# Eight units of the output projection moved into latent attention, with five banks left to attention's loop and other orders in the norm behind it

## The diff under test

It does five things.

1. `project_unit` is the output projection of one unit, now callable from both stages. Units 0 to 7, those that read the RWKV half, are multiplied in `stage_attention`: two ahead of the loop, one in each of its five turns, one behind it. Banks 0 to 2 hold their sums, so attention's loop gets banks 3 to 7: scores in two banks in turn (was three), turned weights in one (was two).
2. SyncE loads units 19 to 26 in `stage_attention`, as slots 0 to 7 come free, ahead of its wait for `y_made` and unit 15.
3. In `stage_attention` the first query products and their copies go ahead of the group norm's variance.
4. In `stage_ffn` the mixing gate's rows come after unit 10, the MLP gate's after the last unit, and VectorE multiplies the latter only after the residual. A root of a constant at the stage's start makes ScalarE load its table for roots there.
5. The up product of group 0 waits for the pieces of h that each unit reads, where it waited for all of h and for the halo. The halo's mask is waited for ahead of the halo's products, and ScalarE's half of h waits for its own transposes alone.

```
+def project_unit(pe, m, k, y):
+    wait_stream(pe, m, k)
+    w, bank = m["stream"][k % SLOTS], m["bank"]
+    for c in range(4):
+        pe.matmul(bank[c // 2][c % 2 * CH:(c % 2 + 1) * CH, :], y[:, HALO:NT_OWN], w[:, c * T:(c + 1) * T],
+                  start=k == 0, stop=k == KD - 1)
+    for c in range(4):
+        mm = pe.matmul(bank[2][c * QT:(c + 1) * QT, :], y[:, 0:QT], w[:, c * T:(c + 1) * T], start=k == 0,
+                       stop=k == KD - 1)
+    mm.then_inc(m["used"], 1)
...
 stage_attention
-        QN, QR, SWQ, QA, SCORE, PT, OUT, Y = (3, 4), (5, 1), (3, 4), (5, 1, 6, 7), (0, 2, 3), (4, 5), (6, 7), (1, 0)
+        QN, QR, SWQ, QA, SCORE, PT, OUT, Y = (3, 4), (5, 1), (3, 4), (5, 1, 6, 7), (3, 4), 5, (6, 7), (3, 4)
...
             sp.wait_ge(s["qa_made"], 4)
             load_stream(sp, m, d, AT_WK)
+            for n in range(SLOTS, SLOTS + NPAIR):
+                sp.wait_ge(m["used"], n - SLOTS + 1)
+                load_stream(sp, m, d, n)
             sp.wait_ge(s["y_made"], 2)
             load_stream(sp, m, d, AT_WV)
...
             scores(0)
             scores(1)
+            pe.wait_ge(s["gn_scaled"], 5)
+            for k in range(2):
+                project_unit(pe, m, k, y[:, k, :])
             for i in range(TILES):
                 pe.wait_ge(s["prob"], i + 1)
-                if i >= 2:
-                    pe.wait_ge(s["pt"], i - 1)
+                if i:
+                    pe.wait_ge(s["pt"], i)
...
                 if i + 2 < TILES:
                     scores(i + 2)
+                project_unit(pe, m, i + 2, y[:, i + 2, :])
                 pe.wait_ge(s["pt"], i + 1)
...
+            project_unit(pe, m, NPAIR - 1, y[:, NPAIR - 1, :])
             pe.wait_ge(s["ol"], TILES)
...
 stage_ffn
-            for k in range(KD):
+            for k in range(NPAIR, KD):
+                project_unit(pe, m, k, m["y_mla"][:, k - NPAIR, :])
-                if k == 2:
+                if k == NPAIR + 2:
                     mod_rows(2 * KD, ROWS_M, ROWS_MH)
-                if k == 5:
-                    mod_rows(5 * KD, ROWS_F, None)
...
+            mod_rows(5 * KD, ROWS_F, None)
             pe.wait_ge(s["gate_m"], 3)
-            pe.wait_ge(s["gate_f"], 2)
             pe.wait_ge(s["sq"], 3)
...
-                    if g == 0:
-                        if i == 0:
-                            pe.wait_ge(s["root2"], 1)
-                            pe.wait_ge(s["masked"], 1)
-                            pe.wait_ge(s["h2"], KD)
+                    if g == 0 and i < UPU // 2:
+                        pe.wait_ge(s["h2"], 2 * i + 2)
+                    elif g == 0:
+                        pe.wait_ge(s["h2_late"], 2 * i + 2 - KD // 2)
...
+            act.activation(stat[:, 15:16], m["eps"][:, 0:1], ACT.Sqrt)
-            act.wait_ge(s["used"], KD)
+            act.wait_ge(m["used"], KD)
```

More of the change, by code:

```diff
@@ L1514, in _ @@
               .then_inc(s["swapped_k"], 1)
-            for n in range(2):
-                pe.wait_ge(s["gn_sq"], n + 1)
-                pe.matmul(gn_bank(n), con(m, "heads"), dev_sq[:, GN[n], :], start=True,
-                          stop=True).then_inc(s["gn_var"], 1)
             pe.wait_ge(m["loaded_q"], 16)
@@ L1527, in _ @@
                 mm.then_inc(s["qn_made"], 1)
+            for n in range(2):
+                pe.wait_ge(s["gn_sq"], n + 1)
+                pe.matmul(gn_bank(n), con(m, "heads"), dev_sq[:, GN[n], :], start=True,
+                          stop=True).then_inc(s["gn_var"], 1)
             for b in range(2):
@@ L1617, in _ @@
                 act.activation(dev_sq[:, GN[n], :], dev[:, GN[n], :], ACT.Square).then_inc(s["gn_sq"], 1)
+            for b in range(2):
+                act.wait_ge(s["qn_made"], b + 1)
+                act.activation(qn[:, GROUP[b], :], heads(bank[QN[b]]), ACT.Copy).then_inc(s["qn"], 1)
             for n in range(2):
@@ L1621, in _ @@
                                scale=1.0 / CH).then_inc(s["gn_root"], 1)
-            for b in range(2):
-                act.wait_ge(s["qn_made"], b + 1)
-                act.activation(qn[:, GROUP[b], :], heads(bank[QN[b]]), ACT.Copy).then_inc(s["qn"], 1)
             for b in range(2):
@@ L1659, in _ @@
                     act.wait_ge(s["out"], i - 1)
-                dst, src = (ap.rearrange("p (c n) -> p c n", n=P)[:, :, 0:w] for ap in (pt[i % 2], bank[PT[i % 2]]))
+                dst, src = (ap.rearrange("p (c n) -> p c n", n=P)[:, :, 0:w] for ap in (pt[i % 2], bank[PT]))
                 act.activation(dst, src, ACT.Copy).then_inc(s["pt"], 1)
@@ L1806, in _ @@
         def _(sp):
-            for n in range(AT_REST, UNITS):
+            for n in (*range(AT_REST, SLOTS), *range(SLOTS + NPAIR, UNITS)):
                 if n >= SLOTS:
-                    sp.wait_ge(s["used"], n - SLOTS + 1)
+                    sp.wait_ge(m["used"], n - SLOTS + 1)
                 load_stream(sp, m, d, n)
@@ L1836, in mod_rows @@
                 mm.then_inc(s["rows"], 1)
-            for k in range(KD):
-                wait_stream(pe, k)
-                own_rows(k, y(k)[:, HALO:N], k == 0, k == KD - 1)
-                for c in range(4):
-                    mm = pe.matmul(bank[2][QUARTER[c], :], y(k)[:, 0:QT], unit(k)[:, cols(c)], start=k == 0,
-                                   stop=k == KD - 1)
-                mm.then_inc(s["used"], 1)
-                if k == 2:
+            for k in range(NPAIR, KD):
+                project_unit(pe, m, k, m["y_mla"][:, k - NPAIR, :])
+                if k == NPAIR + 2:
                     mod_rows(2 * KD, ROWS_M, ROWS_MH)
-                if k == 5:
-                    mod_rows(5 * KD, ROWS_F, None)
             def over_tokens(of, banks, halo):
@@ L1904, in _ @@
                                       stop=i == UPU - 1 and par == 1)
+                    if g == 0 and i == 0:
+                        pe.wait_ge(s["masked"], 1)
                     for c in range(4):
@@ L2003, in _ @@
             dve.tensor_tensor(gmh[:], bank[ROWS_MH][:], gmh[:], ALU.mult).then_inc(s["gate_m"], 1)
-            dve.wait_ge(s["rows"], 2)
-            for n in range(2):
-                dve.tensor_tensor(gf[:, cols(n)], bank[ROWS_F + n][:], gf[:, cols(n)], ALU.mult).then_inc(s["gate_f"], 1)
             c0 = 3 * KD
@@ L2022, in _ @@
                                          op1=ALU.add).then_inc(s["x1"], 1)
+            dve.wait_ge(s["rows"], 2)
+            for n in range(2):
+                dve.tensor_tensor(gf[:, cols(n)], bank[ROWS_F + n][:], gf[:, cols(n)], ALU.mult).then_inc(s["gate_f"], 1)
             inverse("2", 2)
```

42 lines of the change are left out of this document (20 added, 22 removed).

## The computation

```
h = rms_norm(x, g_pre_mix) * (1 + scale_m) + shift_m
p = h @ w_in
y_rwkv = rwkv7_mixer(p[..., :RWKV_COLS], ...)        # 1024 features
y_mla  = mla_mixer(p[..., RWKV_COLS:], positions, ...)  # 1024 features
o = concatenate([y_rwkv, y_mla]) @ w_out             # 2048 x 2048
x = x + gate_m * rms_norm(o, g_post_mix)
h = rms_norm(x, g_pre_ffn) * (1 + scale_f) + shift_f
u = h @ w_ffn_up                                     # 2048 x 11264, then a causal conv of width 3
o = (gelu(conv(u)[gate]) * conv(u)[val]) @ w_ffn_down   # 5632 x 2048
x = x + gate_f * rms_norm(o, g_post_ffn)
```

## Baseline

| | before |
|---|---|
| median of 3 runs | 1147.77 us (1144.44 to 1150.68) |
| profiled execution, own time | 1144.78 us |
| its span (core 5, the slowest) | 1143.0 us |
| spans of the 8 cores | 1137.1 to 1143.0 us |
| TensorE busy | 1022.6 us (89%) |
| VectorE, ScalarE, GpSimd busy | 48%, 27%, 10% |
| loads of SyncE's queue | 306.86 MB |

### Profiler output for the unedited kernel

The page is one execution under the profiler, slowest core; times in us unless marked ns, Lnnn a source line. Parts: engine busy times, 40 slices in busy tenths (PEclk is TensorE's granted clock), DMA queues, the critical chain, the costliest instruction groups (busy, mean ns, idle before and its releaser), DMA issues. The chain is left out here.

```text
span 1143.0 us, 22098 instructions; the slowest of 8 cores (1137.1 to 1143.0 us)
## 1 busy us (share of the span) xinstructions
PE 1022.6 (89%) x9854; PEld 540.1 (47%) x9854; DVE 543.4 (48%) x875; ACT 305.5 (27%) x595; POOL 111.8 (10%) x53
## 2 busy tenths in 40 slices
PE   4577779999999999999978898969999999999995
PEld 1233436777777767777745655232222222222221
DVE  6766764877878776878796440120111111111102
ACT  3311116334343434343422230020111111111102
POOL 0321102212112120211110000000000000000000
PEclk9789899999999999999999898989999999999998
DMA  9999996357666655645467997987999999999996
GB/s 286 335 315 344 343 332 198 123 184 232 185 217 200 224 188 193 224 182 208 164 233 244 318 351 239 343 299 253 306 342 342 332 342 341 337 341 339 340 346 212
DMA packets 47512, 310.91 MB, mean 272 GB/s; under 512 B 5300, under 2 KB 5300, under 8 KB 15160
## 3 DMA queue, kind: packets, MB, share of 16 engines
q1 hardware_dynamic: 46552, 306.86, 79.3%
q10 hardware_dynamic: 864, 2.62, 0.7%
HBM read 308.41 MB, written 1.05 MB: 271 GB/s over the span
## 5 line engine op out<-in xcount | busy, mean ns | idle before, releaser
L797 DVE CUSTOM_DVE_ANT_0 work<-work,vec 128x2048 f32<-128x2048 f32 x96 | 243.8, 2546 | 42.8 <-DMA work<-in_w_mod 42.8
L1133 PE MATMUL bank<-h_hi,w_parts 128*128 128x512 f32 x512 | 184.5, 424 | 1.8 <-DVE z L784 1.8
L2053 DVE SCALAR_TENSOR_TENSOR ff_conved<-ff_ut,vec,ff_conved 128x64 f32<-128x64 f32 x88 | 24.7, 280 | 310.1 <-ACT ff_conved L1981 309.6
L580 POOL TENSOR_TENSOR w_parts<-w_raw,w_parts 128x1024 fp32r<-128x1024 f32 x32 | 81.8, 2556 | 341.9 <-ACT w_parts L604 341.9
L1133 PEld LDWEIGHTS bank<-h_hi,w_parts 128*128 128x128 f32 x512 | 93.7, 190 | 25.8 <-issue 9.7
L1133 PE MATMUL bank<-h_lo,w_parts 128*128 128x512 f32 x256 | 105.3, 411 | 0.0
L1106 PE MATMUL bank<-piece,work 128*128 128x320 f32 x128 | 51.6, 561 | 40.3 <-DVE work L803 40.3
L1902 PE MATMUL bank<-stream_h,ff_h 128*64 128x512 f32 x328 | 81.0, 615 | 1.1 <-DMA stream_h<-in_w_up 0.9
L1965 ACT ACTIVATE ff_u<-bank 128x512 f32<-128x512 f32 x11 | 6.6, 597 | 252.7 <-PE bank L1906 252.7
L1902 PE MATMUL bank<-work,ff_h 128*64 128x512 f32 x264 | 65.4, 617 | 4.4 <-ACT ff_h L1957 2.9
L1106 PEld LDWEIGHTS bank<-piece,work 128*128 128x128 f32 x128 | 30.0, 244 | 64.7 <-DVE work L803 41.0
(11 more groups left out here) (316 smaller groups left out, 1465.7 us busy)
## 6 DMA issues: line engine op xcount, KB each, us to landing
work<-in_w_mod SPq DMA_DIRECT2D x96, 1024.0 KB, 7.9
stream_h<-in_w_up SPq DMA_DIRECT2D x41, 1024.0 KB, 23.7
work<-in_w_up SPq DMA_DIRECT2D x33, 1024.0 KB, 20.8
work<-in_w_down SPq DMA_DIRECT2D x22, 1024.0 KB, 32.1
w_raw<-in_w_in SPq DMA_DIRECT2D x32, 512.0 KB, 6.8
stream_h<-in_w_down SPq DMA_DIRECT2D x15, 1024.0 KB, 25.8
piece<-in_pieces SPq DMA_DIRECT2D x16, 896.0 KB, 11.9
stream_ring<-in_w_up SPq DMA_DIRECT2D x14, 1024.0 KB, 22.3
```

The lines of the kernel that those rows point to most:

```text
L580: pool.tensor_tensor(m["w_lo"][:, u % 2, :], m["w_raw"][:, u % 2, :], m["w_hi"][:, u % 2, :].bitcast(F32), ALU.subtract).then_inc(s["lo_re ...
L797: dve.tensor_tensor_reduce(buf[:, u % MSLOTS, :], buf[:, u % MSLOTS, :], silu[:], 1.0, vec(m, "b_mod", c), ALU.mult, ALU.add, accum_out=m[ ...
L1133: mm = pe.matmul((b_k if j < 2 else b_v)[:], w[:, u % 2, i * P:(i + 1) * P], h[:, k_, :], start=k_ == 0 and n % 3 == 0, stop=k_ == KD - 1 ...
L2053: dve.scalar_tensor_tensor(out=conved[:, v, j % 4, :], in0=ut[:, v, j % 4, HALO - 1:N - 1], scalar=conv(n, 4 * v + 1), in1=conved[:, v, j ...
```

## Expected

The weight load queue was taken as the bound, its end set by the release that restarts it: 14.0 us earlier, less 1 by choice, took 1144.8 to 1131.8, plus 3.0 to the median gave 1134.8 us; range 1128 to 1143.

## Measured

The kernel now needs 1.3% less time.

| | before | changed |
|---|---|---|
| median | 1147.77 us | 1131.13 us |
| range | 1144.44 to 1150.68 us | 1130.42 to 1135.97 us |
| ratio, with its 95% interval | 1 | 0.9865 [0.9818, 0.9913] |
| profiled execution: own time, span (core 5) | 1144.78, 1143.0 us | 1135.97, 1134.2 us |
| TensorE busy | 1022.6 us | 1025.1 us (90%) |

The account below looks back on a forecast made before the run.

Parts of the forecast that it names:

- end of the V product (`y_made`): End of attention: 22.9 us of added units, less 2.5 of filled waits and 1.7 and 1.8 of clock, 16.9 us later.
- projection's length: In `stage_ffn`: eight units fewer, 22.9 us, and the MLP gate's rows moved out, 2.4 us.
- release (A): End of the MLP's first unit, which frees a slot and restarts the load stream: 14.0 us earlier, at 762.2.
- 371 to 373 us behind the MLP's first product: End of the span: a sign of being right, that it follows the MLP's start by this time.
- more is gained: Rival, 8%: the first unit behind the stage boundary at full clock, 2.1 us, and more from attention; 1128 us.
- slack of the gate's products: In `stage_ffn`: VectorE's mixing gate products done at about 745.3, the first square ready at 746.4; slack about 1 us.
- first rival: ScalarE's small loads share with a deeper SyncE backlog and land 5 us later, costing 4 us: 1139; 13%.
- -4.15 that I counted (table load and wait): Norm: the root's table load, 1.28 us, and TensorE's wait for all of h and the mask, 2.85 us, go.
- clock of the first MLP unit: Start of the MLP: without the wait ahead, the first unit takes 2.87 us for 4.60, a gain of 1.7.
- Half clock in attention: Rival, 6%: fewer banks and new waits make attention's units take 5.0 us for 2.87, 17 us more: 1152.
- pinned stream: Rival, 8%: a memory limit shared by eight cores bounds the stream, so moved gaps give nothing: 1147 to 1148.
- stream's restart at 758 as a floor: Load stream in the norm: its slots are full at 758.0, so the supply allows no earlier restart.

Follow-up runs that it names:

- e4: Changed kernel plus 24 idle products on TensorE just ahead of the MLP's first unit; ratio 0.9907 to the kernel before.
- e5: Changed kernel plus the same 24 idle products, placed in the MLP's group 6; ratio 0.9871 to the kernel before.
- a0: The changed kernel run again with no edit, which also gave its second profile; ratio 0.9894 to the kernel before.
- e3: Changed kernel without the early loads: units 19 to 26 are loaded only after `y_made` and unit 15; ratio 1.0051 to the kernel before.
- e10: Changed kernel plus 12 idle products on TensorE in the norm, between the first sums and their root; ratio 0.9880 to the kernel before.
- e9: Changed kernel with all eight moved projection units ahead of attention's loop and none inside; ratio 0.9910 to the kernel before.
- e8: Changed kernel with VectorE waiting only for the loads it needs, and group 0's transposes of u one unit later; ratio 0.9832 to the kernel before.

## Afterwards

### Why the prediction was right, and where it was not

By my own steps, on core 5, each time counted from the entry of its own execution, changed less before:

| step | forecast | measured |
|---|---|---|
| end of the V product (`y_made`) | +16.9 | +17.7 |
| projection's length | -25.3 | -27.5 |
| projection's end | -8.4 | -10.0 |
| first sums | -8.1 | -8.7 |
| MLP's first product | -12.3 | -12.5 |
| release (A) | -14.0 | -14.1 |
| from the release to the end (B) | 0 | -5.4 |
| entry | 0 | +10.7 |
| span | -13 | -8.8 |

**The bound was right.** The release decides and the end follows it by a nearly fixed time: B is 366.2 us in the median for 367.8, and e4 against e5 shows that work ahead of it costs time and the same work later does not. The stated "371 to 373 us behind the MLP's first product" missed on five cores. It did not fit my own sum, which takes 1.7 us off the first unit and so leaves 369.7. Cores 0, 2 and 3, with a slow first unit, have 371.5 to 372.8; cores 1, 4, 6 and 7 have 368.6 to 369.2, and core 5 has 364.4.

On core 5 the -5.4 of B was forecast as 0 and is luck for the sum. Part of it can be read: group 1's first unit ran at full clock on cores 5 and 6 alone, the two with the smallest B (361.5 and 364.1). Core 5 also ends 7 us behind the others, and its last transfers take 30.39 us for the 33.32 of the earlier trace rows. In a0 the last transfers of core 4, which ends 8.5 us behind, took 30.39 us as well; I read this as the load of the neighbours falling away at the end, which no run tested. It is not the whole of it, as that core's B is 366.0. The rest stays open.

**Attention** came within a us: +17.7 for +16.9. The third scores lose their wait and their half clock, the V product takes 3.79 us, and units in the loop take 2.9. The 0.8 too much is no cost of the loop. The variance of the group norm moved behind my mark, so the queries' last product now starts 14.2 us after the entry (669.17 less 655.00) and was at 13.1 before (657.42 less 644.31):

```profile
669.17 3.79 PE L1578 MATMUL bank<-work 128*128 128x66 f32 x32
```

That us stood ahead of the mark before. So A understates the gain by about 1 us, and the variance is what I had costed at nothing: whether its move gains or loses a few tenths stays open beneath the scatter of the entry.

**The step that was mis-sized: the projection's length.** I counted -22.9 for eight units and -2.4 for the rows, and left the first unit behind the stage's end at half clock (its 2.1 us were in the rival "more is gained"). The forecast of -25.3 was -27.5: the unit took 2.9 us, as TensorE now comes to the boundary at full clock and waits 1.58 us there for 1.82. That held on seven of eight cores in this profile and on four in the second one; on the others the unit costs 1.6 us more.

**The step that failed: the slack of the gate's products.** I gave VectorE's gate 27.6 us behind the stage's first product and 0.4 us of lead on the projection's end. On core 5 it began 29.2 us behind (756.13 less 726.96) and was done 3.2 us after that end. The first sums waited 3.3 us in place of 2.1, and the residual's gate product, next on VectorE, held the second sums by some tenths, about 1.7 us in all. The outcome of the first rival thus came true on two cores of eight here and three in the second profile, in less than half of the size that I gave it (4 us). Its cause did not, as there was no deeper backlog. The shorter projection takes more than half of the blame, 2.2 us: from the stage's first product to its end it took 27.8 us where I had 30.0. The loads take the other 1.6. The last of the five loads landed 26.7 us after its issue on core 5, and 25.4 before, but that is scatter between cores (23.0 to 26.3 before, 23.4 to 26.7 now, with nearly the same median). I had read one core and kept a slack smaller than this scatter.

The backlog that I feared for these loads was not there: unit 15, issued just ahead of them, landed after 6.4 us on core 5, and after 6.1 before. The queue had carried the early loads by then. It is in e3 that eight more units stood in the queue: they were issued there beside the small loads, in 11.1 us from 717.69 on. First unit 15 in the changed kernel (core 5: KB, us to landing), then units 19 to 26 in e3 (core 3: start and length of their issue):

```profile
work<-in_w_out SPq DMA_DIRECT2D x1, 1024.0 KB, 6.4
```

```profile
717.69 11.10 SPq L1412 DMA_DIRECT2D stream_h<-in_w_up  x8
```

In e3 the last small load landed after 21.9 to 27.4 us, 26.2 in the median, for 25.5 before, and not 24 us later. The Trainium skill (DMA: Bandwidth & Descriptors, section on queues, rings and completion order) says that an engine takes turns between its queues packet by packet; the trace of e3 agrees. The two errors, 1.6 gained up to the projection's end and 1.0 to 1.7 lost behind it, nearly cancel in the -14.1: the sum was right partly by luck.

**The norm.** From the first sums to the MLP's product it was 11.7 us for 15.4; -3.7 for the -4.15 that I counted (table load and wait). The waits for the table and for h are gone as forecast. The last 0.4 may be the late gate again. On the six cores where it is not late this stretch took 10.4 to 11.9 us (15.0 to 15.9 before on all eight), as the transposes took 3.4 to 3.8 us and the halo's 1.0 to 1.7; so the term of 4.15 fits in the middle of a scatter that I had not counted.

**The clock of the first MLP unit** was counted at 1.7 us everywhere. Core 5 gave it: 2.9 us for 4.6. Four cores did not, as core 0 here, where the unit costs 4.4 to 5.05 us with no wait ahead of it:

```profile
748.29 3.68 PE L1917 MATMUL bank<-work,ff_h 128*64 128x512 f32 x8
```

So this term is worth 1.7 us on half of the cores. A is 115.2 only on cores 4 and 7, where nothing else was lost; cores 1 and 5 had the fast unit too, and 117.6 and 117.7, as core 1 began the projection with a slow unit and core 5 had the late gate. In e10, which keeps TensorE at work in the norm, all eight cores have the fast unit.

**The other rivals.** Half clock in attention did not come: 1.00 from 655 to 714. The Trainium skill (TensorE: Matmul & The Clock Gate, section "A second HAM failure mode: psum-queue depth-cycling") says that cycling through PSUM banks leaves short idle spells that let the clock oscillate. By that, five banks should suffer more than eight; here the clock rose, and e9, with the same five banks, lost it again where waits of 0.3 to 0.7 us stood. So in these kernels the half clock came with the waits and not with the number of banks. The pinned stream was refuted by e4 and e5 for this kernel, but e3 shows how near it is. The stream's restart at 758 as a floor came out: on core 5 the slots were full 3.9 us ahead of the release, 8.3 us earlier than before where I had 8.4. The gap that I put at 4 to 6 us is 3.9 on core 5 and almost nothing on core 7, so that core had little more to gain. "Without a gap" from 690 on was missed by the 1.2 us around `y_made`.

**The size.** 13 us were forecast and 15.5 measured; the median of 1131.1 is 3.7 below the 1134.8. The 1 us taken off for other cores was not needed; A fell by 13.6 in the median and B by 1.6, which I had at 0. The entry of the slowest core, 10.7 us later in the profiled execution, is why that execution's span shows only 8.8.

### What to carry to other kernels

- When a load queue is the bound at the end, find its last stop and ask what releases it. Here the release came 13.6 us earlier and the kernel ended 15.5 us earlier; 5.4 us of work added ahead of the release cost 2.4 to 4 us, and in the middle nothing. This holds until the gap is gone.
- Where moved products free the slots earlier, let the loads go earlier too: without the early loads this change was slower than no change. Then look at what waits on small loads beside the stream, since a shorter path finds them late.
- Compare executions from a common mark on each core, not from the span's start, when the start of a stage scatters more than the effect.

### What the runs showed of the hardware that I had not expected

- Whether a short piece runs at full clock differs between cores that run the same instructions. In the changed kernel's profile the MLP's first unit took 2.93 us on four cores and 4.4 to 5.05 on the other four. In the profiles of the changed kernel, a0, e3 and e5 to e8, 19 cores began the projection with a slow unit, and 18 of them began the MLP with a fast one; of the 37 that began it fast, 14 did. In these profiles a saving of clock at one place was thus often given back at the next; why, no run shows.
- More products can shorten a path: 12 idle ones in a wait (2.8 us of TensorE's time) made A 2.9 us shorter.
- A core's entry into attention varied from 632.3 to 656.5 us over the profiles, with the same code in the stage before, and it was not always the same core that came last. That is more than the whole change is worth.
